# Input projection of a two-layer hybrid trunk: the low parts of the weights subtracted on GpSimd instead of VectorE

## The diff under test

The function `weights_low` and its calls leave VectorE's program. GpSimd's gets the same function with a running count: it makes the first three halves, and then, after each g, a, z, dt and xbc of the order, the halves up to the one that ScalarE casts at the same place. The order of VectorE's taps stays, with nothing between them. Loads, casts and matmuls stay as they were.

```diff
@@ VectorE
-                def weights_low(h):
-
-                    dve.wait_ge(*W("wh_made", h + 1))
-                    f = slice(0, half_width(halves, h))
-                    TT(wlow[:, h % 4, f], whalf[:, h % 4, f], whigh[:, h % 4, f].bitcast(F32), ALU.subtract).then_inc(
-                        S("wl_made"), 1)
-
...
                 rows_low(NT - 1)
-                for h in range(LEAD + 2):
-                    weights_low(h)
...
                 for h in range(LEAD + 2, ahead):
                     conv_steps(per_half)
-                    weights_low(h)
                 for j in range(XBC // P):
                     if j == 2:
                         dt_quantities()
                     taps(j)
                     conv_steps(per_tile)
-                    if ahead + j < len(halves):
-                        weights_low(ahead + j)
                 conv_steps(KD * K31)
@@ GpSimd
                 ins.then_inc(S("pads_ready"), 1)
+                low = [0]
+
+                def weights_low(upto):
+
+                    for h in range(low[0], min(upto + 1, len(halves))):
+                        pool.wait_ge(*W("wh_made", h + 1))
+                        f = slice(0, half_width(halves, h))
+                        TT(wlow[:, h % 4, f], whalf[:, h % 4, f], whigh[:, h % 4, f].bitcast(F32), ALU.subtract).then_inc(
+                            S("wl_made"), 1)
+                        low[0] = h + 1
+
+                weights_low(LEAD - 1)
                 for kind, j in order:
                     if kind == "adaT" and j >= FIRST:
                         modulation(j)
-                    if kind != "a":
-                        continue
-                    pool.wait_ge(*W("act_job", jobs.index(("a", j)) + 1))
-                    for s in segs(main):
-                        f = g31 + c31(0 if s == 0 else NCT)
-                        w = slice(SEG[s][0], SEG[s][0] + SEG[s][1])
-                        ins = TT(vT[:, j, f:f + SEG[s][1]], asb[:, w], sg[:, w], ALU.mult)
-                    ins.then_inc(S("v_made"), 1)
+                    if kind == "a":
+                        pool.wait_ge(*W("act_job", jobs.index(("a", j)) + 1))
+                        for s in segs(main):
+                            f = g31 + c31(0 if s == 0 else NCT)
+                            w = slice(SEG[s][0], SEG[s][0] + SEG[s][1])
+                            ins = TT(vT[:, j, f:f + SEG[s][1]], asb[:, w], sg[:, w], ALU.mult)
+                        ins.then_inc(S("v_made"), 1)
+                    if kind in ("g", "a", "z", "dt", "xbc"):
+                        weights_low(released(halves, kind, j) + (4 if kind == "z" else LEAD))
```

## What the kernel has to compute

```python
p_lat = u_lat @ w_in                                  # 1024 -> 2048 (xBC) + 32 (dt) + 1024 (z) + 2048 (conformer)
xbc = silu(depthwise_conv(proj[..., :XBC_DIM], conv_w, conv_b))               # 5 taps
v = proj[..., Z_END:Z_END + D_CONF] * sigmoid(proj[..., Z_END + D_CONF:])      # "a" * sigmoid("g")
v = silu(layer_norm(depthwise_conv(v, cm_dw_w, cm_dw_b), cm_ln_g, cm_ln_b))    # 31 taps
```

## The kernel as it stood

| | |
|---|---|
| time, median of 3 | 3180.96 us (3179.98 to 3180.97) |
| profiled execution | 3182.56 us, span 3180.8 us |
| busy in the span | PE 2623.9 (82%), DVE 2094.6 (66%), ACT 1374.5 (43%), POOL 438.4 us (14%) |
| TensorE's granted clock, mean | 0.926 of full |
| 31-tap steps, L1702 DVE | x464, 429.1 us, mean 925 ns |
| 5-tap steps, L1654 DVE | x128, 141.4 us, mean 1105 ns |
| L752 PE, idle before uhi,whigh | 39.5 us, 39.0 of it until DVE's wlow L1670 |
| chain that ended last, share | PE 49%, DVE 24%; L1702 9%, L1654 2%, L1670 2% |

### Its profile

The page is one execution under the profiler, slowest core; times in us unless marked ns, Lnnn a source line. Parts: engine busy times, 40 slices in busy tenths (PEclk is TensorE's granted clock), DMA queues, the critical chain, the costliest instruction groups (busy, mean ns, idle before and its releaser), DMA issues.

```text
span 3180.8 us, 36250 instructions
## 1 busy us (share of the span) xinstructions
PE 2623.9 (82%) x12859; PEld 1780.3 (56%) x12859; DVE 2094.6 (66%) x2572; ACT 1374.5 (43%) x1958; POOL 438.4 (14%) x478
## 2 busy tenths in 40 slices
PE   4999997687948999999996789987894877877773
PEld 3778784455736777777774668855572322222221
DVE  2999998876457999999995799989753211111112
ACT  5221335335646787787784522435342211121111
POOL 0220005421033010000001100024300000000001
PEclk8999998888968999999998799998996999999997
DMA  7764211015576999999997323110147999999996
GB/s 260 241 228 157 61 40 53 14 47 187 184 268 261 375 380 382 373 380 382 372 379 244 104 78 89 42 65 14 65 175 293 399 403 400 399 402 404 400 404 243
DMA packets 257916, 766.97 MB, mean 241 GB/s; under 512 B 19118, under 2 KB 107246, under 8 KB 257806
## 3 DMA queue, kind: packets, MB, share of 16 engines
q1 hardware_dynamic: 232231, 691.61, 57.3%
q0 software_dynamic: 18880, 68.30, 6.8%
q10 hardware_dynamic: 6695, 5.60, 0.5%
HBM read 727.66 MB, written 37.78 MB: 241 GB/s over the span
## 4 chain that ended last, share of the span: by engine, by line
PE 49%; DVE 24%; DMA 11%; SPq 9%; ACT 4%; issue 3%; POOL 0%; DVEq 0%; ACTq 0%; POOLq 0%
PE PS L987 23%; DVE cacc L1702 9%; SPq L656 7%; PE PS L752 6%; PE PS L946 6%; DMA wraw<-in_exp_w_gate 5%; DMA wraw<-in_exp_w_down 4%; PE PS L1034 3%; PE PS L772 2%; PE PS L681 2%; DVE acc L1654 2%; SPq L647 2%; DVE wlow L1670 2%; DVE GB L1799 1%; PE PS L930 1%
## 5 line engine op out<-in xcount | busy, mean ns | idle before, releaser
L1927 DVE TENSOR_TENSOR wlo<-wr,whi 128x1408 fp32r<-128x1408 f32 (+1 forms) x427 | 593.8, 1453 | 53.4 <-ACT whi L1437 53.3
L1437 ACT CAST whi<-wr 128x1408 fp32r<-128x1408 f32 (+1 forms) x432 | 508.0, 1241 | 44.6 <-PE PS L987 39.2
L1702 DVE SCALAR_TENSOR_TENSOR cacc<-vT,par,cacc 128x783 f32<-128x783 f32 (+1 forms) x464 | 429.1, 925 | 14.2
L1034 PE MATMUL PS<-wraw,selF 128*64 128x512 f32 (+1 forms) x1536 | 340.3, 585 | 103.5 <-DMA wraw<-in_exp_w_up 59.6
L752 PE MATMUL PS<-uhi,whigh 128*128 128x512 f32 (+1 forms) x896 | 319.6, 357 | 39.5 <-DVE wlow L1670 39.0
L752 PE MATMUL PS<-uhi,wlow 128*128 128x512 f32 (+1 forms) x896 | 314.6, 351 | 0.0
L752 PE MATMUL PS<-ulo,whigh 128*128 128x512 f32 (+1 forms) x896 | 314.0, 350 | 0.0
L1034 PEld LDWEIGHTS PS<-wraw,selF 128*64 128x64 f32 x1536 | 105.4, 141 | 329.9 <-issue 180.4
L2001 DVE TENSOR_TENSOR gB<-PS,gB 64x1408 f32<-64x1408 f32 x16 | 25.9, 1617 | 370.6 <-ACT gB L1508 370.6
L2245 POOL TENSOR_TENSOR eps<-masks 128x1 f32<-128x1 f32 x64 | 39.6, 619 | 1365.5 <-DVE idg L1921 982.9
L752 PEld LDWEIGHTS PS<-uhi,whigh 128*128 128x128 f32 x896 | 173.8, 194 | 78.5 <-issue 36.1
(11 more groups left out here) (298 smaller groups left out, 4656.9 us busy)
## 6 DMA issues: line engine op xcount, KB each, us to landing
wr<-in_exp_w_gate SPq DMA_DIRECT2D x128, 704.0 KB, 7.4
wr<-in_exp_w_up SPq DMA_DIRECT2D x128, 704.0 KB, 7.4
wr<-in_exp_w_down SPq DMA_DIRECT2D x176, 512.0 KB, 5.4
wraw<-in_exp_w_gate SPq DMA_DIRECT2D x64, 1408.0 KB, 22.9
wraw<-in_exp_w_up SPq DMA_DIRECT2D x64, 1408.0 KB, 24.6
wraw<-in_exp_w_down SPq DMA_DIRECT2D x80, 1024.0 KB, 20.9
aslot<-in_ada_w SPq DMA_DIRECT2D x44, 1024.0 KB, 8.3
whalf<-in_w_in SPq DMA_DIRECT2D x80, 512.0 KB, 3.9
```

The lines of the kernel that those rows point to most:

```text
L1034: m = pe.matmul(dst(kk, b, w), x_[kk], wraw[:, slot + kk, f:f + w], start=first, stop=last[kk])
L1437: act.copy(whi[:, slot, 0:width], wr[:, slot, 0:width]).then_inc(S("hi_made"), 1)
L1702: chain(STT(a, vT[:, j, v0 + k + 1:v0 + k + 1 + vw], tap(k + 1), a, ALU.mult, ALU.add))
L1927: TT(wlo[:, slot, 0:width], wr[:, slot, 0:width], whi[:, slot, 0:width].bitcast(F32), ALU.subtract).then_inc(S("lo_made"), 1)
```

## A guess before measuring

VectorE was taken as nearly as full as TensorE in both projections. 14 to 36 us of VectorE time lost, some 15 us given back and about 1 us per layer summed to about +8 us: 3189 us, range 3168 to 3206.

## Measured

Change in run time: +1.9%.

The changed kernel takes 3240.67 us (median of 4, 3235.26 to 3242.65) against 3180.97 us: 1.0186 times as long, 95% interval 1.017 to 1.0202. The profiled execution took 3242.65 us, its span is 3240.8 us, the mean clock of TensorE 0.916 of full.

The account below looks back on a forecast made before the run.

Parts of the forecast that it names:

- The bound: In both projections VectorE is nearly as full as TensorE: 58.36 us of 60 in layer 0, 57.92 in layer 1.
- The direction of the trade: Between taps, GpSimd's subtraction costs VectorE 1.4 to 1.8 us a half against 1.23 saved: 14 to 36 us for 72 halves.
- The low figure: Beside GpSimd's 128x1024 multiplications a 770-column tap took 2.54 us against 1.1, so VectorE lost 1.4 us per tile.
- The high one: Taps beside GpSimd's 512-column product of v lost 0.9 us; for 1024 columns, twice the size, 1.8 us.
- What was saved: All 80 full subtractions leave VectorE, 1.225 us each, about 98 us; some 72 us of it stand between taps.
- The waits for late casts: VectorE drops its waits for late casts; counted within the some 15 us given back together.
- The waits given back: Some 15 us together: TensorE's waits for subtractions queued behind seven or nine taps, VectorE's for late casts and first xbc products.
- The sum: The terms for both projections and each layer's start together make about +8 us, predicted 3189 us.
- each layer's first subtraction: At the start of each layer the first subtraction ends about 1 us later.
- The way to the other side: Taps slowed less, say 0.9 us a half: VectorE gains 24 us and the waits go too, 3155 us; faster 0.24.

## Review

### Why the prediction was wrong

It forecast slower, which came true, but by 8 us where 60 came, and its range ended at 3206 us.

**The cause.** The changed kernel is slower because GpSimd's subtractions hold up VectorE's taps (the multiply-add steps of the two convolutions) for longer than VectorE's own subtractions took. A tap that meets GpSimd's subtraction of one block of weights (128x1024, a "half") lasts 3.07 us where it takes 1.05 alone, so a subtraction that cost VectorE 1.225 us of its own time costs it 2.02 us of waiting. With the order of the kernel before and GpSimd's subtractions merely added, of which nothing is read, the kernel took 139 us more. With GpSimd's subtractions cut to 8 of 1024 columns and the low part left out, the changed kernel took 3130.61 us. What is held up is a tap that reads two tensors of SBUF: with the accumulator of layer 1's 31-tap steps in PSUM no step there was lengthened (232 of them, 759 ns at most), and the changed kernel fell from 3240.67 to 3186.51 us. Three last steps of a tile that wrote SBUF wholly within a subtraction, but read one tensor of SBUF only, took 750 ns at most, so the output is not what meets.

The Trainium skill, "SBUF — State Buffer", section "Who interferes with whom", says that a VectorE instruction with two SBUF inputs contends with a GpSimd one that reads SBUF, since its second input comes through the read interface that the two share; the run with the accumulator in PSUM agrees. The Trainium skill, "SBUF — State Buffer", section "Summary: rules for kernel authors", says that of two such instructions the second to issue is blocked until the first has finished. In the meeting measured closest, the tap began when 2.22 us of GpSimd's instruction were left (159.66 to 161.88 us) and lost 2.02, nearly all of them.

**The bound was right.** The prediction said that VectorE is nearly full in both projections, so that what its taps lose comes out at the end. The projections end 30 us later in layer 0 and 28 in layer 1, and from 60 to 520 us 76% of the chain that ends last are steps of the two convolutions.

**The direction of the trade was right, its size was not: first miss.** The prediction estimated that GpSimd takes 1.4 to 1.8 us of VectorE's time for a half, 0.2 to 0.5 us worse than before, 14 to 36 us in all. Measured by the lengthened taps it is 2.02 us. Over all first, middle and last steps of both convolutions, VectorE's busy time rose from 616 to 765 us, 149 us, or 1.82 for each of the 82 subtractions, some of which met no tap. The low figure came from another operation: the product of xtok with a per-head value spread over the columns of a head, beside which a tap takes 2.54 us and so loses 1.5; why it loses less there no run tells. The high one came from doubling the loss beside a product of 512 columns. In the trace of before, a product for v of 256 columns lengthens a tap from 1.05 to 1.39 us and one of 512 to 1.95, losses of 0.34 and 0.90. From there to the 2.02 of a subtraction of 1024 columns each doubling more than doubles the loss. The straight line through the first two, 0.56 us for 256 columns, would have given 0.90 + 2 x 0.56 = 2.02 us. At that loss the 72 subtractions between taps cost 57 us more than before, not 14 to 36.

**What was saved was right.** The prediction took the saving as VectorE's own subtractions, less those ahead of the taps. They were 100.6 us in all, and the five ahead of each layer's taps, some 12 us, lay in time in which VectorE waits anyway: after the change it idles there for the first v, 26.2 and 18.1 us. So 88 us are saved and 149 lost, 61 us, and the kernel is 59.7 us slower. The waits for late casts went as forecast (31.1 us before), but the wait for v stands in their place.

**The waits given back: second miss.** The prediction gave back 15 us for waits that would go. TensorE's waits for low parts did fall, from 53.4 to 20.7 us, but in the changed kernel it waits 76.9 us for transposes behind the taps instead, where it waited 7.2: TensorE got its operand sooner in a stage whose end VectorE sets. The 61 us above account for the 59.7 with nothing given back. With the subtractions cut to 8 columns on either engine, the kernels took 3130.61 us (GpSimd) and 3133.1 us (VectorE), so their place in the order is worth about 2.5 us there, in kernels in which VectorE has time to spare.

**The sum does not follow from its terms.** The middle of 14 to 36 us is 25; less 15, and with 1 us for each layer's first subtraction, this makes +12 and not +8. The upper end, 36 and 2 with nothing given back, is 3219 us, beyond the range that was stated. Both are small beside the two misses.

**The way to the other side**, the faster outcome of 3155 us, needed a loss of 0.9 us a half. The steps that met a subtraction with the accumulator in SBUF lost about 2.0 us in the rows of both layers, and the mean over all 82 is 1.82. Its terms do not make its time either: 24 us gained and 15 of waits would be 3142.

### What to carry to other kernels

Before work moves from a full VectorE to GpSimd, price it by what a VectorE instruction loses beside it, not by what GpSimd takes: here 1.225 us moved cost 2.02. Read that loss from rows of the same kind of operation at two sizes and extend by the slope, not by proportion; here, the one case tried, the slope gave the measured loss. If the two must run side by side, keep all but one of the tensors that VectorE reads out of SBUF: an accumulator in PSUM took the whole loss away from the steps that used it, and layer 1, in which it lay there, came out 26 us quicker than before the change. And take a wait of TensorE as won only where the engine that sets the pace gets free too.

### What the hardware showed beside it

- The lengthening also strikes steps with one SBUF tensor: the first step of a 5-tap tile (a tensor_scalar) took 623 ns in the median of the changed kernel's 32, and up to 2644 ns; no run here tells why it is held as well. With the accumulator in PSUM, the first step of layer 1's 31-tap tiles was not held, two of the eight lying within a subtraction: 807 to 815 ns, but 542 is what it took in SBUF when nothing met it.
- GpSimd is held up in turn. Its subtraction took 2702 ns in the median beside taps with two SBUF inputs, up to 3148, and 2405 ns in the layer whose 31-tap steps accumulate in PSUM.
- A 31-tap step is as quick with its accumulator in PSUM (742 ns at least, for 512 columns) as in SBUF (741).
